# Gate tiles beside the choice of keys, and three smaller moves of work between TensorE, VectorE, ScalarE and GpSimd

## The edit

Four moves are made. In the mixer, gate tiles 0 and 1 of the attention and the query tiles are made in the order q0, gate 0, q1, gate 1, q2 while the choice is still running on VectorE; the weight stream is reordered to match, and GpSimd makes the low parts up to the unit of q2. The low parts of the mixed tiles come ahead of the third block's index scores and of the first rounds of choice. In the hybrid layers, the gated norm's second root comes ahead of three scalings and one low part. GpSimd's part of the last subtraction waits for the layer norm's root.

```diff
@@ -208,7 +208,7 @@
 def low_by_gpsimd(m, u):
-    return m.unit.get(("mixed", 3), 0) + 2 <= u <= m.unit.get(("a", KD - 1), 0) + 1
+    return m.unit.get(("mixed", 3), 0) + 2 <= u <= m.unit.get(("q", 2), 0)
 def split(m, s, u):
@@ -246,13 +246,14 @@
     e.memset(m.ONES[:, :], 1.0).then_inc(*s["ones"].add())
     e.wait_ge(*s["rowed"]())
     e.dma_start(m.ins["scratch"], m.ROW[0:8, :].unsqueeze(1).to_broadcast([8, P, 384])).then_inc(*s["stored_rows"].add())
-    for u in range(m.unit.get(("mixed", 3), 0) + 2, m.unit.get(("a", KD - 1), 0) + 1 + 1):
+    for u in range(m.unit.get(("mixed", 3), 0) + 2, m.unit.get(("q", 2), 0) + 1):
         e.wait_ge(*s["unit_hi"](u))
         e.tensor_tensor(m.WL[:, u % RING, :], m.RAW[:, u % RING, :], m.WH[:, u % RING, :].bitcast(F32), ALU.subtract).then_inc(
             *s["unit_low"].add(u))
-    e.wait_ge(*s["stored_rows"]())
-    e.dma_start(m.STRIP[:, :, :], m.ins["scratch"].rearrange("h p c -> h (p c)")[:, 127:127 + P * 383]
-                .rearrange("h (p c) -> p h c", c=383)[:, :, 0:256]).then_inc(*s["strip"].add())
+        if u == m.unit["poolgate", 5]:
+            e.wait_ge(*s["stored_rows"]())
+            e.dma_start(m.STRIP[:, :, :], m.ins["scratch"].rearrange("h p c -> h (p c)")[:, 127:127 + P * 383]
+                        .rearrange("h (p c) -> p h c", c=383)[:, :, 0:256]).then_inc(*s["strip"].add())
     for L in range(2):
         e.wait_ge(*s["decay"](L))
         e.dma_start(m.ins["decays"][L], m.acF[0:16, :]).then_inc(*s["rates"].add(L))
@@ -288,6 +289,7 @@
             weights(c, 1)
         e.wait_ge(*s["rstd"]("rest", L))
+        e.wait_ge(*s["step"](("ln", L), "root"))
         for k in range(3, KD):
             e.tensor_tensor(m.X[:, k, :], m.X[:, k, :], m.RSTD[:, 1, :], ALU.subtract).then_inc(*s["rest_off"].add(L, k))
@@ -330,8 +332,8 @@
         place["tile"] += 1
         return place["tile"] % 2
-    def dense(hi, lo, nk, key, reader, n=T, **how):
-        b = m.bank[key] = next_bank()
+    def dense(hi, lo, nk, key, reader, n=T, at=None, **how):
+        b = m.bank[key] = next_bank() if at is None else at
         free(b)
         product(psum[b][0:how.get("cols", P), 0:n], hi, lo, nk, key, **how)
         emptied[b] = s[reader](*key)
@@ -536,27 +538,37 @@
         emptied[b] = s["lo"]("att", h)
     e.wait_ge(*s["copied"]("v"))
-    for h in range(8):
+    def attgate(j):
+        dense(A_hi, A_lo, KD, ("attgate", j), "gated", at=2 + j % 2 if j > 1 else None)
+    query(0)
+    attgate(0)
+    logits(0)
+    query(1)
+    attgate(1)
+    logits(1)
+    query(2)
+    turn_probs(0)
+    weigh_values(0)
+    logits(2)
+    turn_probs(1)
+    for h in range(3, 8):
         query(h)
-        if h > 1:
-            weigh_values(h - 2)
+        weigh_values(h - 2)
         logits(h)
-        if h:
-            turn_probs(h - 1)
-    def attgate(j):
-        dense(A_hi, A_lo, KD, ("attgate", j), "gated")
-    attgate(0)
+        turn_probs(h - 1)
+    attgate(2)
     weigh_values(6)
     turn_probs(7)
-    attgate(1)
+    attgate(3)
     weigh_values(7)
     for j in range(KD):
         dense(lambda k: m.BH[:, k, :], lambda k: m.BL[:, k, :], KD, ("b", j), "updated",
               need=lambda k: e.wait_ge(*s["lo"]("att", k)))
-        if j + 2 < KD:
-            attgate(j + 2)
+        if 0 < j < KD - 3:
+            attgate(j + 3)
     group(A_hi, A_lo, KD, [("out", j) for j in range(4)], "copied", ("merged",))
@@ -1047,23 +1059,29 @@
     def att_gate(j):
         e.wait_ge(*s["gated"]("attgate", j))
         tanh(m.SQ[:, j % 2, :], m.SQ[:, j % 2, :], "attgate", j)
-        feed(m.unit["attgate", j] + 3)
+    att_gate(0)
+    feed(m.unit["attgate", 0] + 3)
     for h in range(8):
         if h > 1:
             att_hi(h - 2)
         if h:
             probs_out(h - 1)
         exponents(h)
-    att_gate(0)
+        if h == 0:
+            att_gate(1)
+            feed(m.unit["attgate", 1] + 3)
     att_hi(6)
+    feed(m.unit["attgate", 2] + 3)
     probs_out(7)
-    att_gate(1)
+    feed(m.unit["attgate", 2] + 4)
     att_hi(7)
     e.wait_ge(*s["lo"]("att", 7))
     e.dma_start(m.memX[:, :, :], m.ins["mem"]).then_inc(*s["mem"].add())
+    feed(m.unit["b", 0] + 3)
     for j in range(2, KD):
         att_gate(j)
+        feed(m.unit["b", j - 2] + 4)
     feed(m.unit["b", KD - 1] + 2)
@@ -1309,10 +1327,11 @@
             square(("ssm", L, j // 4), j % 4, m.XS[:, j, :])
         first = m.unit["zs", L, KD - 1] + 1
         for k in range(4, KD + 4):
+            if k == KD + 1:
+                rstd(("ssm", L, 1), 0)
             out_hi(k)
             if k in (5, 9, 11):
                 feed(first + {5: 3, 9: 4, 11: 5}[k])
-        rstd(("ssm", L, 1), 0)
         for k in range(KD + 4, 2 * KD):
             out_hi(k)
         last = m.unit["z", L, KD - 3]
@@ -1498,6 +1517,13 @@
     index_scores(1)
     N0, N1 = 16, T + 16
+    def pool_gate(j):
+        e.wait_ge(*s["tile"]("poolgate", j))
+        if j > 1:
+            e.wait_ge(*s["tanhed"]("poolgate", j - 2))
+        e.tensor_tensor(m.SQ[:, j % 2, :], bank("poolgate", j), R0, ALU.mult).then_inc(*s["gated"].add("poolgate", j))
     e.memset(m.UP[:, :, 0:16], 0.0).then_inc(*step("up"))
     after("up")
     for g, win in enumerate(POOL_WINDOWS):
@@ -1517,28 +1543,20 @@
         after("mean", g)
         e.tensor_tensor(src[:, N0:N0 + 16], dst[:, N0:N0 + 16], U[:, N0:N0 + 16], ALU.subtract).then_inc(*step("pooled", g))
         after("pooled", g)
+        if g == 3:
+            pool_gate(0)
         low(m.BL[:, g, :], src[:, N0:N1], m.BH[:, g, :], "pooled", g)
-    def pool_gate(j):
-        e.wait_ge(*s["tile"]("poolgate", j))
-        if j > 1:
-            e.wait_ge(*s["tanhed"]("poolgate", j - 2))
-        e.tensor_tensor(m.SQ[:, j % 2, :], bank("poolgate", j), R0, ALU.mult).then_inc(*s["gated"].add("poolgate", j))
     def pool_part(j):
         e.wait_ge(*s["tanhed"]("poolgate", j))
         e.wait_ge(*s["tile"]("a", j))
         stt(m.G[:, j, :], m.G[:, j, :], 1.0, bank("a", j), ALU.add, ALU.mult).then_inc(*s["merged"].add("a", j))
-    pool_gate(0)
-    index_scores(2, (0, 1))
-    choose(1)
     for g in range(4):
         low(m.BL[:, 4 + g, :], bank("mixed", g), m.BH[:, 4 + g, :], "mixed", g,
             scale=m.PAR[:, Q_PSCALE + g:Q_PSCALE + g + 1])
-    choose(1)
-    index_scores(2, (2, 3))
-    choose(2)
+    index_scores(2)
+    choose(3)
     pool_gate(1)
     index_scores(3, (0, 1))
     choose(2)
@@ -1554,16 +1572,9 @@
         pool_part(j)
         choose(1)
         pool_part(j + 1)
-    scaled(m.qC[:, 0, :], bank("q", 0), "q", 0)
-    choose(48)
-    after("mask", 3)
-    e.wait_ge(*s["strip"]())
     def query(h):
-        if h:
-            scaled(m.qC[:, h % 2, :], bank("q", h), "q", h)
-        feed(m.unit["q", h] + 2)
+        scaled(m.qC[:, h % 2, :], bank("q", h), "q", h)
     def masks(h):
         t = h % 2
@@ -1609,7 +1620,6 @@
         if j > 1:
             after("merge", j - 2)
         e.tensor_tensor(m.SQ[:, j % 2, :], bank("attgate", j), R0, ALU.mult).then_inc(*s["gated"].add("attgate", j))
-        feed(m.unit["attgate", j] + 2)
     def merge(j):
         sq = m.SQ[:, j % 2, :]
@@ -1622,30 +1632,51 @@
     def merged_lo(k):
         low(m.AL[:, k, :], m.G[:, k, :], m.AH[:, k, :], "merged", k, scale=0.5)
-    for h in range(8):
+    query(0)
+    choose(3)
+    att_gate(0)
+    choose(4)
+    query(1)
+    choose(48)
+    after("mask", 3)
+    e.wait_ge(*s["strip"]())
+    masks(0)
+    maxima(0)
+    att_gate(1)
+    masks(1)
+    normalise(0)
+    maxima(1)
+    query(2)
+    feed(m.unit["q", 2] + 1)
+    probs_out(0)
+    normalise(1)
+    feed(m.unit["q", 2] + 2)
+    att_lo(0)
+    masks(2)
+    probs_out(1)
+    maxima(2)
+    for h in range(3, 8):
         query(h)
-        if h:
-            normalise(h - 1)
-        if h > 1:
-            att_lo(h - 2)
+        feed(m.unit["q", h] + 2)
+        normalise(h - 1)
+        att_lo(h - 2)
         masks(h)
-        if h:
-            probs_out(h - 1)
+        probs_out(h - 1)
         maxima(h)
-    att_gate(0)
     normalise(7)
     att_lo(6)
+    feed(m.unit["attgate", 2] + 3)
     probs_out(7)
-    att_gate(1)
     att_lo(7)
+    feed(m.unit["attgate", 2] + 4)
     for j in range(KD):
         if j == 6:
             for k in range(3):
                 merged_lo(k)
         merge(j)
         if j < KD - 2:
-            feed(m.unit["attgate", j + 1] + 3)
             att_gate(j + 2)
+            feed(m.unit["b", j] + 3)
         elif j == KD - 2:
             feed(m.unit["b", KD - 1] + 2)
             for k in range(3, 6):
@@ -2065,13 +2096,14 @@
             if j > 3:
                 out_lo(j - 4)
         first = m.unit["zs", L, KD - 1] + 1
-        for k in range(1, 4):
-            gain(k, 1)
-        for k in range(4, KD):
+        for k in range(4, 7):
             out_lo(k)
             if k == 5:
                 feed(first + 3)
         inverse_root(("ssm", L, 1), 0, EPS2, scale=1.0 / 512)
```

(12 more changed lines are left out.)

## The computation

```python
def _mixer_sublayer(h, w_in, pool_w, pool_scale, w_proj_pool, w_proj_attn, rel_bias_table, w_out):
    B, S, _ = h.shape
    proj = h @ w_in
    ...
    u_pool, q, k, v, q_idx, k_idx, w_idx, g_pool, g_attn = jnp.split(proj, offs, axis=-1)
    a = _pool_mixer(u_pool, pool_w, pool_scale) @ w_proj_pool
    att = _sparse_attention(q.reshape(B, S, ATTN_HEADS, ATTN_HEAD_DIM), k, v,
                            q_idx.reshape(B, S, IDX_HEADS, IDX_DIM), k_idx, w_idx,
                            rel_bias_table)
    b = att @ w_proj_attn
    merged = jax.nn.sigmoid(g_pool) * a + jax.nn.sigmoid(g_attn) * b
    return merged @ w_out

# in _sparse_attention, for each block of 128 queries
        dots = jnp.einsum('bthd,bsd->bths', qib, k_idx).astype(jnp.float32) * idx_scale
        score = jnp.einsum('bths,bth->bts', jax.nn.relu(dots), wb.astype(jnp.float32) * w_scale)
        score = jnp.where(causal[None], score, -jnp.inf)
        _, sel = lax.top_k(score, n_sel)          # 128 keys of up to 512
        ...
        p = jax.nn.softmax(logits, axis=-1).astype(vg.dtype)
        return jnp.einsum('bhtk,btkd->bthd', p, vg)

# in the two hybrid layers
def gated_rmsnorm(y, z, w):
    b, l, _ = y.shape
    g = (y * jax.nn.silu(z)).astype(jnp.float32).reshape(b, l, N_SSM_GROUPS, D_INNER // N_SSM_GROUPS)
    g = g * lax.rsqrt(jnp.mean(g * g, axis=-1, keepdims=True) + RMS_EPS)
    return (g.reshape(b, l, D_INNER) * w.astype(jnp.float32)).astype(y.dtype)

def layer_norm(x, g, bias):
    ...
    return ((xf - mu) * lax.rsqrt(var + LN_EPS) * g + bias).astype(x.dtype)
```

## The kernel as it stood

| | before |
|---|---|
| median of 3 runs | 1685.1 us (1682.63 to 1686.71) |
| the profiled execution | 1685.31 us, its span 1684.0 us |
| TensorE matmul busy | 1627.6 us (97%) |
| VectorE busy | 1075.7 us (64%) |
| ScalarE busy | 702.8 us (42%) |
| GpSimd busy | 83.0 us (5%) |
| mean granted TensorE clock | 0.987 of full |

### One profiled run, no edit

How to read it: one execution, slowest core, us unless ns; L and a number is a source line. 1 busy time by engine, 2 the same in 40 slices (tenths; PEclk the granted TensorE clock), 3 DMA queues, 4 the chain that set the end, 5 groups by cost and what they waited for, 6 DMA issues and landing times.

```text
span 1684.0 us, 21035 instructions
## 1 busy us (share of the span) xinstructions
PE 1627.6 (97%) x8244; PEld 1321.6 (78%) x8244; DVE 1075.7 (64%) x1772; ACT 702.8 (42%) x1323; POOL 83.0 (5%) x95
## 2 busy tenths in 40 slices
PE   9897899999999999999999999999999999999997
PEld 6675677888777888888877888888887888888786
DVE  5788883466757555542258777767446877775735
ACT  4231343254453223332224476654224456664423
POOL 0041000000000000000000011100001001110001
PEclk9999899999999999999999999999999999999998
DMA  6431112232212322333313333322221323332221
GB/s 220 83 106 63 63 51 91 97 112 101 88 51 88 100 92 96 100 113 102 111 63 112 102 89 89 97 92 88 100 88 59 118 88 89 89 89 88 88 76 50
DMA packets 44658, 154.91 MB, mean 92 GB/s; under 512 B 6040, under 2 KB 6296, under 8 KB 44432
## 3 DMA queue, kind: packets, MB, share of 16 engines
q1 hardware_dynamic: 38736, 136.88, 24.1%
q0 software_dynamic: 5392, 15.34, 4.1%
q10 hardware_dynamic: 432, 1.35, 0.2%
HBM read 149.74 MB, written 3.80 MB: 91 GB/s over the span
## 4 chain that ended last, share of the span: by engine, by line
PE 77%; DVE 13%; issue 4%; ACT 4%; DMA 1%; POOL 0%; DVEq 0%; ACTq 0%; POOLq 0%
PE bank L317 22%; PE bank L322 22%; PE bank L320 22%; PE bank L361 9%; PE bank L365 2%; DVE WL L1351 2%; DVE XS L1365 1%; ACT MX L1257 1%; DVE AL L1365 1%; DVE SC L1491 1%; DVE G L1365 1%; DVE T L1489 1%; DVE OL L1365 1%; DVE X L1420 1%; ACT WH L928 0%
## 5 line engine op out<-in xcount | busy, mean ns | idle before, releaser
L317 PE MATMUL bank<-AH,WH 128*128 128x512 f32 x1352 | 540.7, 400 | 17.6 <-DVE WL L1351 13.8
L320 PE MATMUL bank<-AH,WL 128*128 128x512 f32 x1352 | 528.1, 391 | 0.0
L322 PE MATMUL bank<-AL,WH 128*128 128x512 f32 x1352 | 505.4, 391 | 1.0 <-DVE AL L1365 1.0
L1351 DVE TENSOR_TENSOR WL<-RAW,WH 128x1024 fp32r<-128x1024 f32 x239 | 290.7, 1220 | 172.7 <-ACT WH L928 172.6
L928 ACT ACTIVATE WH<-RAW 128x1024 fp32r<-128x1024 f32 x250 | 262.0, 1052 | 180.8 <-PE bank L317 179.0
L317 PEld LDWEIGHTS bank<-AH,WH 128*128 128x128 f32 x1352 | 254.7, 188 | 83.6 <-issue 21.4
L322 PEld LDWEIGHTS bank<-AL,WH 128*128 128x128 f32 x1352 | 254.2, 188 | 55.8 <-DVE AL L1365 1.8
L320 PEld LDWEIGHTS bank<-AH,WL 128*128 128x128 f32 x1352 | 254.9, 189 | 53.5 <-issue 2.9
L322 PE MATMUL bank<-OL,WH 128*128 128x512 f32 x256 | 95.0, 391 | 0.0
L1239 ACT ACTIVATE PW<-PW,ST 128x256 f32<-128x256 f32 (+1 forms) x128 | 60.1, 471 | 51.1 <-DVE ST L1922 51.1
L317 PE MATMUL bank<-OH,WH 128*128 128x512 f32 x192 | 77.2, 402 | 0.8 <-ACT OH L935 0.8
(11 more groups left out here) (290 smaller groups left out, 2287.8 us busy)
## 6 DMA issues: line engine op xcount, KB each, us to landing
RAW<-ws_dram SPq DMA_DIRECT2D x252, 512.0 KB, 3.2
A<-decay_rows POOLq DMA_DIRECT2D x16, 512.0 KB, 6.2
SUMS<-weight_rows POOLq DMA_DIRECT2D x16, 128.0 KB, 2.8
WSP<-weight_rows POOLq DMA_DIRECT2D x16, 128.0 KB, 2.7
out_dram<-X SPq DMA_DIRECT2D x8, 256.0 KB, 2.1
X<-x_dram SPq DMA_DIRECT2D x7, 256.0 KB, 6.8
bias_rows<-ROW POOLq DMA_DIRECT2D x1, 1536.0 KB, 34.1
STRIP<-bias_rows POOLq DMA_DIRECT2D x1, 1024.0 KB, 6.4
```

What stands on the lines that cost most here:

```text
L317: w = e.matmul(o, wh, hi(k), start=k == 0, stop=False, skip_group_check=True)
L320: w = e.matmul(o, wl, hi(k), start=False, stop=False, skip_group_check=True)
L322: w = e.matmul(o, wh, lo(k), start=False, stop=k == nk - 1, skip_group_check=True)
L1351: e.tensor_tensor(m.WL[:, j, :], m.RAW[:, j, :], m.WH[:, j, :].bitcast(F32), ALU.subtract).then_inc(*s["unit_split"].add(u))
```

## A guess before measuring

TensorE, busy 97% of the span, was taken to bound the kernel. Gains of 10.7 + 2 + 3 + 1, less about 1 us of new waits, made 16 us: 1669 us, range 1660 to 1678.

## Measured

Change in run time: -1.5%.

The changed kernel took 1659.99 us (median of 4, 1659.41 to 1661.58), against 1685.2 us before: a ratio of 0.9853, 95% interval 0.9836 to 0.9871, or 25.2 us less. That is the very lower edge of the predicted range of 1660 to 1678 us (0.01 us outside it before rounding).

The account below looks back on a forecast made before the run.

Parts of the forecast that it names:

- The attention stage: From before the second query tile to heads 0 and 1: 10.7 us of hole, 2 us of clock, less about 1 us of waits.
- 10.7 us of hole filled: Before the second query tile: two gate tiles taken from later work run while VectorE chooses, filling the hole, 10.7 us.
- 2 us of clock given back: Around the second query tile, at granted clocks 0.68 and 0.64: the clock should give back perhaps 2 us.
- 1 us of new waits: The part of the new waits beyond the remaining slack, taken off the sum: about 1 us.
- the one wait of 12.9 us: TensorE, before the second query tile, waits once for a weight unit's low part, made by VectorE after nine choice rounds.
- New waits of about 3 us: TensorE meets new waits at the logits and turns of heads 0 and 1, put at 3 us inside the remaining slack.
- The feared 15 to 20 us of new holes: Delayed masks, turns and values of heads 0 and 1 open holes with low clock, about 1688 us; chance of slower 0.03.
- The mixed tiles, forecast at 3 us: Early on, index scores and a round moved behind the mixed tiles' low parts: about 2 us, and 1 us of clock.
- the hybrid layers, forecast at 1 us together: The gated norm's earlier root and the quieter GpSimd give about 1 us together.

## Afterwards

### Why the prediction was right in direction and its sum too small

The main cause of the 25.2 us is that TensorE now has four independent tiles to make while VectorE finishes the choice of keys and works up to the first turn of probabilities, where it had one. With that part alone the kernel took 1670.45 us against 1684.34 us, 13.9 of the 25 us; with the queries moved ahead but the gate tiles left behind the heads it took 1683.49 us. The rest comes from the mixed tiles (putting their order back cost 3.3 us) and from the hybrid layers' roots (7.4 us in the traces of before and after).

- **The attention stage, forecast at 11.7 us (10.7 us of hole filled, 2 us of clock given back, 1 us of new waits): 13.9 us by the median, 14.5 us in the trace.** The size was near, but the hole was read too short and put down to the wrong cause, so that the sum is near is partly luck. The prediction took it for the one wait of 12.9 us ahead of the second query, for a weight's low part. In fact it reaches from the first query tile to the first turn (the transposition of a head's probabilities), over 20 us (about 156 to 180 or 183 us), since TensorE has nothing but two heads' logits to make for the heads until masks, maxima and normalising follow the choice. The second query tile was already in it, half of it at low clock. The two gate tiles are both fully taken from later work (10.7 us). On top, with this part alone, the query tile of head 3 started 2.3 us sooner (193.05 against 195.32 us), and a wait of 1.2 us for the last head's probabilities is gone, ahead of which VectorE had made a gate's product.
- **Splitting by GpSimd alone does not do it.** The listed wait was for a weight's low part, and with only GpSimd's longer range the kernel took 1683.75 us, 0.6 us less, with a new wait of 11.2 us for the scaled second query. With the queries ahead as well, but the gates behind the heads, it took 1683.49 us. The listed releaser was only the first of several in the same program order.
- **New waits of about 3 us, and a clock that gives back 2 us: the first a little too low, the second too high.** After the change TensorE waits 1.1, 0.6 and 2.6 us at the second logits, first turn and first values, 4.3 us in all. The low clock cost the second query some 2.8 us before (8.2 us for a tile that takes some 5.4 at full clock). After, it costs the first values and the logits behind them 1.8 us (3.87 and 2.57 us, where the next head's take 2.32 each), so about 1 us came back. The 2.6 us has no releaser in the list; it ended 0.1 us after VectorE's copy of the turned probabilities, and ahead of that copy (181.30 us) VectorE made head 1's maxima, the third query's scaling and a weight's low part, while the turn had ended at 179.45. So it looks like the price of VectorE's order, which no run varied. The feared 15 to 20 us of new holes did not come.
- **The mixed tiles, forecast at 3 us: 3.3 us by the median; 2.7 to 4.1 us at the masks in the traces.** The first query tile came 5.6 us sooner, of which 1.2 to 1.4 us was the clock of that execution (two other kernels with the same instructions up to there scaled it at 151.3 and 151.5, this one at 150.1). TensorE's waits from 70 to 120 us fell from 7.2 us (3.5, 1.9 and 1.8) to 3.2 us (2.6 and 0.6). Against a run with the old order, 4.1 of the 5.6 us reached the first masks, because one round of the choice, 1.5 us, also moved behind the query. Against that same run the two other kernels were 2.7 and 2.9 us sooner at the masks. The term was right within what the clock adds.
- **The step that failed: the hybrid layers, forecast at 1 us together; they gave 7.4 us.** The forecast puts the gated norm's earlier root and the quieter GpSimd at 1 us and names no row of these stages. In the kernel before TensorE waited 1.85 us for the gated norm's root in each layer, and both waits are gone. In layer 1 the clock fell to 0.85 and 0.81 behind it, and the stage got 3.4 us shorter where layer 0's got 1.8 us shorter. The rows of layer 1 in the kernel before:

```profile
1582.18 1.16 PE L361 MATMUL bank<-CON,ST 128*128 128x128 f32 x8 [1.85 <-DVE ST L1365]
```

```profile
1585.00:1590.00 5.00, 5.00 (x19) 4.04 (x18) 1.57 (x3) 1.54 (x2) 0.00 (x0) 0.81 0.31 105
```

  At each layer's end TensorE waited 2.0 us for the layer norm's root and now waits 0.8 and 1.0 us: GpSimd's first subtraction had held VectorE's last operation of the root, on 4 columns, for 1.17 us instead of 0.16 (read in layer 1). With the root back in its old place the kernel took 1667.53 us, 7.5 us more, 5.4 of them in the layers, though its fastest execution, at the clock of the changed kernel, took 1663.16 us, 3.2 more; with only GpSimd's wait taken out, 1662.89 us, 2.9 us more, of which the traces show 1.7 in the layers. Had 7 stood for 1, the sum would have been 22 us. Of the 7.4 us, 5.9 are waits (1.85 us twice, 1.2 and 1.0 us), which every trace without the two moves shows; the rest is low clock, which not every trace shows in the same place.

### What to carry to other kernels

When TensorE waits, measure the hole up to the point where its next dependent work can really run at its pace, not up to the first wait in the list (the releaser named there may be only the first of several in the same order); then fill it with independent tiles taken from a later stage, and count those that stand in it already. Two microseconds at every norm's root are worth a look in each layer: they recur, and a low clock behind one nearly doubled it here (3.4 us for a wait of 1.85). Keep GpSimd's elementwise work off the moments in which VectorE runs a short chain that TensorE waits for.

### What the runs showed of the hardware that was not expected

- **A GpSimd operation already under way can hold a VectorE operation until it ends.** VectorE's root operation of 4 columns takes 0.16 us and took 1.17 us when GpSimd had begun 0.1 us before, and ended with GpSimd's first subtraction (about 1.25 us each). That operation reads two operands in SBUF. The Trainium skill, page "SBUF — State Buffer", section "Who interferes with whom", says that a VectorE instruction with two SBUF inputs contends with a GpSimd instruction that reads SBUF, and calls the ports that they share an exclusive lock; the trace agrees, with 1.17 us where 0.16 is usual. The first mask of the choice, a comparison and a multiply by constants over 256 columns, was caught likewise in the kernel before, though it has one SBUF input, which the rule on two inputs does not cover. The timeline there has:

```profile
113.38 2.38 POOL L251 TENSOR_TENSOR WL<-RAW,WH 128x1024 fp32r<-128x1024 f32 x1 [2.00 <-ACT WH L928]
...
113.56 2.34 DVE L1494 TENSOR_SCALAR MSK<-SC 128x256 f32<-128x256 f32 x1
```

  It ended 0.14 us after GpSimd's operation, and TensorE then waited 1.8 us for the pool path's product behind it. In the kernel after the longest of the three masks takes 0.92 us and that wait is gone, which no part of the change aimed at. With the mixed tiles' old order put back both are there again (2.35 and 1.8 us).

- **The same waits are not followed by the same clock.** Up to the heads the kernel with the root put back has the instructions of the changed kernel and the same waits (2.6 and 0.6 us near 75 us), yet its window there reads

```profile
80.00:90.00 10.00, 10.00 (x36) 6.38 (x36) 7.16 (x17) 4.55 (x7) 4.77 (x2) 0.84 0.57 122
```

  against 42 matmuls at 0.98 in the changed kernel. With a second such slice (0.66 against 0.83 from 180 to 190 us) it was 2.5 us later at the memory keys. So differences of 2 to 3 us between two single traces need their stage and their waits to be read, and a wait of 1.85 us cost 1.8 us in one layer and 3.4 us in the other of the same execution.
